# Attention scores laid contiguously in three banks, turned probabilities in lots of 4, 3 and 2, pooled products spread over seven turns

## The edit

Scores of a map become one run of 1040 keys over three banks, in pieces of 400, 512 and 128 keys, so no key is counted twice and the sums need no correction. The third bank of map 0 (bank 2) has 384 columns left: the second lot of turned tiles goes there, the other two lots through bank 6, in lots of 4, 3 and 2 tiles. The second lot waits for the exponential of map 0 of the same turn, which reads bank 2; the third lot comes right behind the second. ScalarE scales map 1 of the step before ahead of both exponentials, and VectorE works out that factor at the end of a turn. Pooled products go through turns 0 to 6, and the half products begin at turn 7 and skip none of the later turns with s % 3 < 2. The values are tiled by 128 keys.

```diff
--- before.py
+++ after.py
@@ -55,11 +55,12 @@
 OFF = (0, 348, 694)
 WID = (348, 346, 346)
 CHS, CHW = 346, 348
-LS = 3 * CHW
-
-KEY0 = [OFF[c] + P * j for c in range(3) for j in range(3)]
-KEYS = [(P, P, WID[c] - 2 * P)[j] for c in range(3) for j in range(3)]
-KPOS = [CHW * c + OFF[c] - CHS * c + P * j for c in range(3) for j in range(3)]
+TILES = (range(0, 4), range(4, 7), range(7, NT))
+TURN_AT = ((6, 0), (2, P), (6, 0))
+SCORE0 = 2 * 512 + P - L
+PIECES = ((0, SCORE0, 512), (1, 0, 512), (2, 0, P))
+
+
 PADW = 8
 LP = L + 2 * PADW
 ROUNDS = -(-CAP // 8)
@@ -194,8 +195,8 @@
         stage = [at(f"stage{i}", 190976 + i * 2784, [2, CHW], F32R) for i in (0, 1)]
 
         stk = [at(f"stk{i}", off, [2, 3, L], F32R) for i, off in ((0, 0), (1, 41344))]
-        probs_a = [at(f"probs_a{i}", 83200 + i * 4192, [LS]) for i in range(3)]
-        probs_b = [at(f"probs_b{i}", off, [LS]) for i, off in ((0, 83200 + 3 * 4192), (1, 197760))]
+        probs_a = [at(f"probs_a{i}", 83200 + i * 4192, [L]) for i in range(3)]
+        probs_b = [at(f"probs_b{i}", off, [L]) for i, off in ((0, 83200 + 3 * 4192), (1, 197760))]
         aT_hi = at("aT_hi", 170112, [NT, 3 * P], F32R)
         aT_lo = at("aT_lo", 183936, [NT, 3 * P], F32R)
 
@@ -316,6 +317,15 @@
         PS = ctx.enter_context(nc.psum_tensor("PS", [P, 8, 512], F32))
 
         qs_r = [PS[:, 6 + i, 0:CHW] for i in (0, 1)]
+
+        def score_at(m, R):
+            return PS[0:R, 3 * m:3 * m + 3, :].rearrange("p b n -> p (b n)")[:, SCORE0:SCORE0 + L]
+
+        def turned_at(b, R):
+
+            n, (bank, at) = TILES[b], TURN_AT[b]
+            return slice(n[0], n[-1] + 1), PS[:, bank, at:at + len(n) * P].rearrange(
+                "p (n r) -> p n r", n=len(n))[:, :, 0:R]
 
         def two_banks(b, rows=P):
             return PS[0:rows, b:b + 2, :].rearrange("p b n -> p (b n)")
@@ -377,14 +387,26 @@
         TRIOS = STEPS // 3
 
 
-        half_turns = {s: n for n, s in enumerate([s for s in range(3, TURNS) if s % 3 < 2][:2 * NT])}
+        pool_after = {-1: (0, 1), 0: (2, 3), 1: (4,), 2: (6,), 3: (8,), 6: (11,)}
+        pool_within = {2: (5,), 3: (7,), 4: (9,), 6: (10,)}
+        half_turns = {s: n for n, s in enumerate([s for s in range(3, TURNS) if s % 3 < 2 and s not in pool_within
+                                                  ][:2 * NT])}
+
+        def pool_bank(n):
+            return 6 + n % 2 if n < 4 else 7
+
         b7_use = {}
         for s in range(TURNS):
+            for n in pool_within.get(s, ()):
+                b7_use["pool", n] = len(b7_use)
             if s in half_turns:
                 b7_use["half", half_turns[s]] = len(b7_use)
+            for n in pool_after.get(s, ()):
+                if n >= 4:
+                    b7_use["pool", n] = len(b7_use)
             if s % 3 == 1 and s >= 4:
                 b7_use["pv", (s - 4) // 3] = len(b7_use)
-        assert len(b7_use) == TRIOS + 2 * NT
+        assert len(b7_use) == TRIOS + 2 * NT + 3 * GROUPS - 4
 
 
 
@@ -753,7 +775,7 @@
             act.wait_ge(s_par, 16 * 6)
             for t in range(NT):
                 act.wait_ge(proj_done, t + 1)
-                act.activation(v_hi[0:KEYS[t], t, :], PS[0:KEYS[t], 4 + t % 4, :], ACT.Copy).then_inc(proj_taken, 1)
+                act.activation(v_hi[0:ROWS[t], t, :], PS[0:ROWS[t], 4 + t % 4, :], ACT.Copy).then_inc(proj_taken, 1)
             cut_block_hi(0)
             cut_block_hi(1)
             for n in range(3 * GROUPS):
@@ -798,7 +820,7 @@
                 if m == 0 and s >= 2:
                     act.wait_ge(diff_ready, s - 1)
                 p = probs_a[s % 3] if m == 0 else probs_b[s % 2]
-                act.activation(p[0:R, :].rearrange("p (c t) -> p c t", c=3), PS[0:R, 3 * m:3 * m + 3, 0:CHW], ACT.Exp,
+                act.activation(p[0:R, :], score_at(m, R), ACT.Exp,
                                bias=nb[0:R, s % 2, m:m + 1], scale=SCALE, accum_out=zs[0:R, s % 2, 0, m:m + 1]
                                ).then_inc(exp_done, 1)
 
@@ -815,8 +837,8 @@
                 act.wait_ge(tr_done, 3 * s + b + 1)
                 if s % 3 == 0 and s:
                     act.wait_ge(pv_third, s - 3 + b + 1)
-                act.activation(aT_hi[:, 3 * b:3 * b + 3, col:col + R],
-                               PS[:, 6, 0:3 * P].rearrange("p (n r) -> p n r", n=3)[:, :, 0:R], ACT.Copy).then_inc(tr_hi, 1)
+                ks, src = turned_at(b, R)
+                act.activation(aT_hi[:, ks, col:col + R], src, ACT.Copy).then_inc(tr_hi, 1)
 
             def take_pv(j):
                 h, at = j // 3, 3 * P * (j % 3)
@@ -825,10 +847,10 @@
                 act.activation(mixT[:, h, at:at + N], PS[:, 7, 0:N], ACT.Copy).then_inc(b7_taken, 1)
 
             def take_pool(n):
-                g, c = n // 3, n % 3
+                g, c = n % GROUPS, n // GROUPS
                 act.wait_ge(pool_done, n + 1)
-                act.activation(mixT[:, HEADS + g, OFF[c]:OFF[c] + WID[c]], PS[:, 6 + n % 2, 0:WID[c]], ACT.Identity,
-                               scale=psc[:, g:g + 1]).then_inc(pool_taken, 1)
+                act.activation(mixT[:, HEADS + g, OFF[c]:OFF[c] + WID[c]], PS[:, pool_bank(n), 0:WID[c]], ACT.Identity,
+                               scale=psc[:, g:g + 1]).then_inc(pool_taken if n < 4 else b7_taken, 1)
 
             def take_half(n):
                 R = ROWS[n // 2]
@@ -851,8 +873,6 @@
                     act.wait_ge(o_ready, j - 1)
                 act.activation(o_rt[j % 2][:, 0:W], PS[:, o_bank(j), 0:W], ACT.Sqrt, bias=eps[:, 0:1]).then_inc(ort, 1)
 
-            for n in range(4):
-                take_pool(n)
             for s in range(TURNS):
                 turn = 0 <= s - 2 < STEPS
                 for j in early_subln.get(s - 1, ()):
@@ -868,17 +888,18 @@
                         act.wait_ge(s_stage[i], 16 * 3 * HEADS)
                 if turn:
                     take_hi(s - 2, 0)
-                if s < STEPS:
-                    exps(s, 0)
-                if turn:
-                    take_hi(s - 2, 1)
                 if 0 <= s - 1 < STEPS:
                     scale_map1(s - 1)
                 if s < STEPS:
+                    exps(s, 0)
+                for n in pool_after.get(s - 1, ()):
+                    take_pool(n)
+                if turn:
+                    take_hi(s - 2, 1)
+                if s < STEPS:
                     exps(s, 1)
-                if s < 2:
-                    for n in range(4 * s + 4, 4 * s + 8):
-                        take_pool(n)
+                for n in pool_within.get(s, ()):
+                    take_pool(n)
                 if s in half_turns:
                     take_half(half_turns[s])
                 if turn:
@@ -1092,7 +1113,7 @@
 
 
             for t in range(NT):
-                R = KEYS[t]
+                R = ROWS[t]
                 dve.wait_ge(proj_taken, t + 1)
                 dve.tensor_tensor(v_lo[0:R, t, :], PS[0:R, 4 + t % 4, :], v_hi[0:R, t, :].bitcast(F32), ALU.subtract
                                   ).then_inc(v_lo_ready, 1)
@@ -1154,28 +1175,18 @@
             def row_max(s, m):
                 R = ROWS[s % NT]
                 dve.wait_ge(scores, 2 * s + m + 1)
-                return count(dve.tensor_reduce(mx[0:R, s % 2, m:m + 1], PS[0:R, 3 * m:3 * m + 3, 0:CHW], AX.XY, ALU.max))
+                return count(dve.tensor_reduce(mx[0:R, s % 2, m:m + 1], score_at(m, R), AX.X, ALU.max))
 
             def exp_bias(s, m, max_done):
                 R, b = ROWS[s % NT], s % 2
                 dve.wait_ge(dve_chain, max_done)
                 dve.tensor_scalar(nb[0:R, b, m:m + 1], mx[0:R, b, m:m + 1], -SCALE, None, ALU.mult).then_inc(nb_ready, 1)
 
-            def twice_counted(s):
+            def row_sums(s):
 
                 R, b = ROWS[s % NT], s % 2
                 dve.wait_ge(exp_done, 2 * s + 2)
-                for m, p in enumerate((probs_a[s % 3], probs_b[b])):
-                    twice = p[0:R, :].rearrange("p (c t) -> p c t", c=3)[:, 1:3, 0:2]
-                    done = count(dve.tensor_reduce(zs[0:R, b, 1, m:m + 1], twice, AX.XY, ALU.add))
-                return done
-
-            def row_sums(s, twice_done):
-
-                R, b = ROWS[s % NT], s % 2
-                dve.wait_ge(dve_chain, twice_done)
-                link(dve.tensor_tensor(zs[0:R, b, 2, :], zs[0:R, b, 0, :], zs[0:R, b, 1, :], ALU.subtract))
-                return count(dve.reciprocal(zs[0:R, b, 3, :], zs[0:R, b, 2, :]))
+                return count(dve.reciprocal(zs[0:R, b, 3, :], zs[0:R, b, 0, :]))
 
             def map1_factor(s, recip_done):
                 R, b = ROWS[s % NT], s % 2
@@ -1193,10 +1204,10 @@
             def take_lo(s, b):
 
                 R, col = ROWS[s % NT], (s % 3) * P
+                ks, src = turned_at(b, R)
                 dve.wait_ge(tr_hi, 3 * s + b + 1)
-                dve.tensor_tensor(aT_lo[:, 3 * b:3 * b + 3, col:col + R],
```

(90 more changed lines are left out.)

## The program it belongs to

```python
s = einsum('bhmqd,bhmkd->bhmqk', qblk, k) * scale        # m = 0, 1: two score maps, 1040 keys
p = softmax(s, axis=-1)
a = p[:, :, 0] - lam * p[:, :, 1]
o = einsum('bhqk,bhkd->bhqd', a, v)                      # then RMS norm of o
...
y = einsum('blgc,gcd->blgd', d, pool_w)                  # pooled products, 4 groups
mix = concatenate([attn, pool], axis=-1)
h = h + einsum('blm,md->bld', mix, w_out)
h = h + expert_choice_ffn(rms(h, ln2_g))
```

## Where the time went without the edit

| what | value |
|---|---|
| time, median of 3 runs | 1925.9 us |
| the profiled execution | 1926.35 us, span 1924.4 us |
| TensorE busy | 1771.9 us (92%) |
| VectorE busy | 1513.2 us (79%) |
| ScalarE busy | 1310.1 us (68%) |
| turning of the probabilities, first and last start | 281.8 us and 534.2 us |
| stretch 300 to 460 us: TensorE, VectorE, ScalarE busy | 157.31, 131.62, 115.67 of 160 us, granted clock 1.00 |
| stretch 500 to 520 us: TensorE busy | 14.71 of 20 us, granted clock 0.83 |
| a lot of three turned tiles on TensorE | 0.49 to 0.55 us |
| first copies (ScalarE) of two turns without half products | at 499.63 us and 506.03 us |

### One profiled run, no edit

How to read it: one execution, slowest core, us unless ns; L and a number is a source line. 1 busy time by engine, 2 the same in 40 slices (tenths; PEclk the granted TensorE clock), 3 DMA queues, 4 the chain that set the end, 5 groups by cost and what they waited for, 6 DMA issues and landing times.

```text
span 1924.4 us, 38018 instructions
## 1 busy us (share of the span) xinstructions
PE 1771.9 (92%) x15796; PEld 1610.8 (84%) x15796; DVE 1513.2 (79%) x1583; ACT 1310.1 (68%) x1736; POOL 971.5 (50%) x579
## 2 busy tenths in 40 slices
PE   4999969999789349999999999999999999999996
PEld 4799847776545149999999999999999999999995
DVE  5128868888774678988988888888888889889883
ACT  5127767777622217777878878878878878778783
POOL 1045630000012019948659569568578587586581
PEclk8999989999889659999999999999999999999998
DMA  6012494141146339999999999999999999999993
GB/s 202 14 53 82 118 215 100 46 95 57 44 142 200 112 110 331 336 330 337 373 350 336 371 353 349 363 348 359 351 348 368 353 339 367 352 338 377 337 340 75
DMA packets 243226, 484.39 MB, mean 252 GB/s; under 512 B 9296, under 2 KB 28496, under 8 KB 242928
## 3 DMA queue, kind: packets, MB, share of 16 engines
q1 hardware_dynamic: 233968, 452.15, 66.3%
q0 software_dynamic: 9088, 29.83, 7.1%
HBM read 452.19 MB, written 29.75 MB: 250 GB/s over the span
## 4 chain that ended last, share of the span: by engine, by line
PE 64%; POOL 10%; DVE 9%; ACT 7%; issue 7%; DMA 1%; SPq 0%; ACTq 0%; DVEq 0%; POOLq 0%
PE PS L1716 14%; PE PS L1707 14%; PE PS L1710 7%; PE PS L1713 7%; POOL a_bf L682 4%; POOL act_f L681 3%; PE PS L1630 3%; PE PS L1495 3%; PE PS L1470 3%; PE PS L1549 3%; PE PS L1425 2%; POOL a_hl L689 2%; PE PS L1527 2%; ACT w_hi L937 2%; PE PS L1510 2%
## 5 line engine op out<-in xcount | busy, mean ns | idle before, releaser
L1329 DVE TENSOR_TENSOR w_lo<-raw,w_hi 128x2048 bf16<-128x2048 f32 x384 | 927.1, 2416 | 137.4 <-ACT w_hi L937 130.9
L937 ACT ACTIVATE w_hi<-raw 128x2048 fp32r<-128x2048 f32 x384 | 733.1, 1910 | 37.2 <-PE PS L1716 35.6
L681 POOL TENSOR_TENSOR act_f<-silu,up_s 128x260 f32<-128x260 f32 x128 | 204.1, 1594 | 298.4 <-issue 285.9
L1716 PE MATMUL PS<-x_hl,w_hi 128*128 128x260 f32 x2048 | 309.4, 293 | 0.0
L689 POOL TENSOR_TENSOR a_hl<-act_f,a_hl 128x260 fp32r<-128x260 f32 x128 | 287.0, 2257 | 26.4 <-ACT a_hl L960 26.4
L1707 PE MATMUL PS<-x_hl,w_hi 128*128 128x260 f32 x2048 | 291.0, 284 | 2.7 <-DVE x_hl L1365 1.2
L1707 PEld LDWEIGHTS PS<-x_hl,w_hi 128*128 128x128 f32 x2048 | 263.7, 189 | 3.9 <-DVE w_lo L1329 1.8
L1716 PEld LDWEIGHTS PS<-x_hl,w_hi 128*128 128x128 f32 x2048 | 260.6, 189 | 0.0
L682 POOL TENSOR_TENSOR a_bf<-silu,up_s 128x260 bf16<-128x260 f32 x128 | 230.8, 1803 | 0.0
L946 ACT ACTIVATE low_sum<-PS 128x260 f32<-128x260 f32 x320 | 123.3, 385 | 124.8 <-PE PS L1716 124.5
L1710 PE MATMUL PS<-x_bf,w_lo 128*128 128x130 bf16 x2048 | 164.4, 222 | 0.0
(11 more groups left out here) (198 smaller groups left out, 3034.3 us busy)
## 6 DMA issues: line engine op xcount, KB each, us to landing
raw<-in_w_gate SPq DMA_DIRECT2D x64, 2048.0 KB, 11.1
raw<-in_w_up SPq DMA_DIRECT2D x64, 2048.0 KB, 9.9
raw<-in_w_down SPq DMA_DIRECT2D x64, 2048.0 KB, 9.1
stk<-parts POOLq DMA_DIRECT2D x24, 520.0 KB, 9.5
w_raw<-in_w_in SPq DMA_DIRECT2D x12, 512.0 KB, 4.6
parts<-stage SPq DMA_DIRECT2D x16, 346.0 KB, 2.9
w_out_r<-in_w_out SPq DMA_DIRECT2D x2, 2048.0 KB, 19.2
sums<-out_half SPq DMA_DIRECT2D x16, 256.0 KB, 2.0
```

The source lines that it names most:

```text
L681: pool.tensor_tensor(act_f[u][:], gate[:], up_s[u][:], ALU.mult).then_inc(a_mul, 1)
L937: act.activation(w_hi[n % CUT][:], raw[g % RAW][:, :, 256 * u:256 * u + 256], ACT.Copy).then_inc(hi_ready, 1)
L1329: dve.tensor_tensor(w_lo[n % CUT][:], raw[g % RAW][:, :, 256 * u:256 * u + 256], w_hi[n % CUT][:].bitcast(F32), ALU.subtract).then_inc(lo_ ...
L1716: ins = pe.matmul(PS[:, b + 1, 0:2 * CAP], hi[:, k, two], of_hl[:, k, :], start=False, stop=ends and k == KD - 1, skip_group_check=True)
```

## Expected

TensorE's own queue was taken to bound attention (157 of 160 us busy): nine trios lose 33 us, the other nine turns some 5, 6 us gained ahead of turn 2, sum +32 us; 1956 us predicted, range 1934 to 1970.

## Timing with the edit

The edit cost 1.6% of the run time.

The changed kernel takes 1954.95 us (median of four runs, 1952.31 to 1957.26) against 1925.34 us for the kernel before; the ratio is 1.0158 with a 95% interval of 1.0139 to 1.0177. It is slower by 29.6 us. The profiled execution took 1957.26 us.

A forecast was written before the change was run, and what follows sets the result against it.

The forecast's parts named there:

- The step from first to second lot takes 3.5 to 3.6 us: Each turn of attention: ScalarE's copy, scaling of map 1 and exponential of map 0 end 3.5 to 3.6 us after first lot starts.
- TensorE then stands 1.4 us a turn: In attention turns, TensorE fills the wait with four turned tiles (0.45) and half the half product (1.72), then stands about 1.4 us.
- Three turns take 24.8 us instead of 21.1: In attention, three turns take 7.9 + 9.9 + 7.0 = 24.8 us against 21.1; nine trios lose 33 us.
- The pooled products leave the path ahead of turn 2, which is 6 us less: Ahead of turn 2, pooled products leave the path: 4.0 us there, about 6 us with their copies in turn 1.
- A lower clock could add: In TensorE's new gaps in attention, a lower granted clock could add time; no size given.
- The last turns lose like all others: Over all 36 attention turns, nine trios lose 33 us and the other nine turns some 5; last turns not set apart.

## Looking back

### Why the prediction was right, and where one of its terms was not

The prediction was slower, 1956 us (1934 to 1970); the kernel took 1954.95 us. The main cause is the one it named. The second lot of turned tiles goes through the bank that also holds the end of map 0's scores, so it waits for the exponential of map 0, which ScalarE reaches only after a copy and the scaling of map 1. TensorE stands for 1.13 us at that wait, though the other half of the half product is ready behind it; that one only starts after the lot. With the wait and ScalarE's new order added to the kernel before, and nothing else, the kernel took 1969.63 us; with the order but without the wait 1930.77 us. The wait alone costs 38.9 us there, a lower clock in some turns included.

In the changed kernel, bringing the exponential forward by one place gave back 13.5 of the 22.1 us in turns 9 to 30 (counted by the starts of the exponential of map 0) and 15.0 us in all. Taking the wait out (all lots through one bank again) gave back 13.2 us in turns 9 to 30; of the other 8.9 us the new widths are about 6.2 and the new order 1.5. But the whole kernel then still took 1953.71 us, because the early turns, the start and the end lost as much. In each of turns 2 to 4 the spread pooled products hold TensorE for 3.3 to 3.4 us until ScalarE is behind its exponential, wait or no wait. With the pooled products put back ahead of turn 2, taking the wait out gave 12.0 us (1957.13 to 1945.15 us).

Point by point:

- *The step from first to second lot takes 3.5 to 3.6 us.* It takes 3.48 us in the trace. Right. The sum of durations in one engine's queue gave it: 0.67 us until the copy, 0.49 for it, 1.06 for the scaling, 1.01 + 0.20 for the exponential and the read of its sum, and 0.05 until the lot. The prediction's own terms (0.65, 0.5, 1.05 and 1.22 us) add up to 3.42 us, a little less than the 3.5 to 3.6 it went on with.
- *TensorE then stands 1.4 us a turn.* It stands 1.13 us by the idle time in the trace, which counts from the modelled end of the last matmul; by the lengths that the chain of waits gives to four tiles and to half the half product it is 3.48 - 0.47 - 1.72 = 1.3 us. Nearly right.
- *Three turns take 24.8 us instead of 21.1.* One such trio takes 24.64 us, the mean over seven is 24.06 against 20.9 us, so the loss is 3.2 us a trio, not 3.7. Right in kind, 17% too large, since the mean holds the trios with a tile of 16 queries, which lose 2.7 us. Turn by turn a full trio takes 7.84, 9.97 and 6.83 us, forecast were 7.9, 9.9 and 7.0; the prediction gave no terms for its 9.9 us.
- *The pooled products leave the path ahead of turn 2, which is 6 us less.* This is the step that failed: the gain ahead of turn 2 was there, and what the move costs behind it was put at nothing. The start was 7.7 us earlier than before, but the gain was lost again by turn 9: with the pooled products put back ahead of turn 2, turn 9 came at 342.5 us, against 342.7 us in the changed kernel, and the whole kernel took 1957.1 us against 1955.0 us. Spread over turns 2 to 6, each pooled product waits for ScalarE to have copied the last one, a copy that stands behind an exponential; the half products, which fill TensorE's queue in these turns in the kernel before, had been moved to turn 7 and later; and in those turns the granted clock was 0.72 and 0.68 where the kernel before had 0.89 to 1.00, so that the scores of a step took up to 3.86 us instead of 2.05. Turns 2 to 9 took 67.5 us instead of 49.8 us; 10.6 of the 17.7 us went with the pooled and half products put back at their old places, and 7.1 us stayed, which is near the 7.7 us that the wait and the order alone cost the kernel before in these turns. TensorE stood for 14.4 us there, and for 6.2 us with those products put back; how much is standing and how much the clock wasn't separated. I had priced what the move takes off the head and not what it puts behind.
- *A lower clock could add.* It did, in turns 2 to 8 (0.82 from turn 2 to turn 9, and 0.97 with the pooled and half products put back). From 342 to 500 us, with a gap of 1.1 us in most turns, the granted clock stayed at 1.00.
- *The last turns lose like all others.* They did not: from turn 30 to the end the changed kernel is 1.0 us shorter. The exponentials of turns 30 to 35 take 4 us more, but what follows takes 5 us less. The shifted half products lie in these turns, and the granted clock in turns 30 to 35 was 1.00, 0.96 and 0.92 in the three kernels that have them there, against 0.79 to 0.86 in the five that have not. The clock alone doesn't give the time: with the half products at their old places, at 0.83, the changed kernel took 1444.9 us from turn 30 to the end, as against 1444.4.

That the total came out within 1.1 us of the forecast is luck: terms of opposite sign were mis-sized. Turns 9 to 30 lost 22.1 us where seven trios at 3.7 us make 25.9; the start gained 7.7 us and not 6; and all other turns lost 16.7 us, where the forecast had 12.4 us for them. That the sign and the steady loss came out is not luck, since the wait that the forecast rests on was found in the trace at its size.

What else the prediction left out is smaller. The new pieces of 400, 512 and 128 columns take 2.05 us for a step's scores (both maps) where three even pieces took 1.94 us in the kernel before with ScalarE's new order, though the columns are 0.4% fewer; and lots of 4, 3 and 2 tiles move three products with the values (0.55 us) into a turn that TensorE bounds, out of one that ScalarE bounds. Together that is about 6 us over turns 9 to 30, worked out from rows. The new order of ScalarE and VectorE alone costs about 5 us (1930.77 us).

Why the second lot had to wait at all: the scores of map 0 lie in columns 0 to 127 of that bank and the turned tiles in columns 128 to 511, so the data never meet. By the Trainium skill, PSUM — Partial Sum Buffer, section "PSUM bank collisions raise a hardware error", two engines may not touch the same bank and quadrant (32 partitions) at once, whatever the address, so a shared bank brings a wait with it. No run here tried it without the wait.

What stays open: with both undone (pooled products ahead of turn 2, all lots through one bank) the kernel still exceeds the kernel before by 20 us, or 23.5 us between the two spans. Turns 9 to 30 hold 13.7 us of that: 1.5 for the order, about 6.2 for the widths, and 4.7 for three turns in which the granted clock fell to 0.79 or 0.80, where the kernel with only the lots put back had 1.00. The order costs another 1.9 us outside these turns. About 9 us are not assigned, and why the clock fell in those three turns isn't known.

### What to carry to other kernels

A bank shared between two uses joins two queues: before a free corner of a bank is used, look up what the engine that reads the other part has ahead of that read, and add those durations up; here copy, scaling and exponential made 3.5 us. An idle stretch that is filled by spreading small work over later turns is only gained if in the later turns the work doesn't wait behind something longer, and if what filled those turns before stays there. Before a wait is taken out, look for another that ends at the same place: here the early turns gained nothing by it, as the pooled product held TensorE there too. And check a forecast by stretches, not by its total: here the total was right to 0.1%, with 10.6 us in the early turns that the forecast had put at nothing.

### What the runs showed of the hardware

The length of a pause alone did not decide the granted clock. In the changed kernel, with a pause of 1.1 us in most turns (TensorE busy 141.2 of 158 us), it stayed at 1.00; with pauses of 3.3 us (busy 11.3 of 18 us) it was 0.72 over the stretch, which is time at the lower of the two levels, 1.2 of 2.4 GHz, mixed with time at full speed. But with the exponential ahead of the scaling, 9 us with such a pause of 3.3 us in them (busy 5.5 us) were at 1.00. And in the kernel with both parts undone it fell to 0.79 over 8 us with TensorE busy for 6.9 of them, behind 13 us at 1.00 in which it had been busy for 12.9, and the longest pause there was 0.9 us. By the Trainium skill, TensorE: Matmul & The Clock Gate, section "HAM oscillation — how this bites in real kernels", pauses between bursts of matmuls bring the engine's clock down to half in the middle of a kernel. The trace of the changed kernel agrees for its pauses of 3.3 us; those of 1.1 us left it at 1.00.

ScalarE's exponential is not over with its row: the read of the accumulated sum (0.20 us) follows, and TensorE's waiting lot started 0.05 us after that read ended (391.77 + 0.20 = 391.97, lot at 392.02).
